# Two PSUM banks exchanged, and the order of splits, tap sums and decay weights moved, in the groups of a state space mixer

**Profile.** One profiled execution on the slowest core, in us unless ns is written; L12 is line 12 of the kernel. 1 busy time (PEld: TensorE's weight loads), 2 busy tenths in 40 slices (PEclk: granted clock), 3 DMA queues, 4 the chain that ended last, 5 costly groups with the idle time before them and its releaser, 6 DMA issues.

```text
span 2108.7 us, 26519 instructions
## 1 busy us (share of the span) xinstructions
PE 1973.5 (94%) x9594; PEld 1570.4 (74%) x9594; DVE 1073.6 (51%) x1891; ACT 871.6 (41%) x1734; POOL 173.9 (8%) x137
## 2 busy tenths in 40 slices
PE   8999999979999999899898689999999879989998
PEld 6788887878888887688888577888887655447773
DVE  4675766354444444467676554343446342035643
ACT  5675664243323334366574534233334220114430
POOL 0110120130000012000010040000004000001100
PEclk9999999999999999999999799999999979988999
DMA  5131124323232320412121122232231212210010
GB/s 186 41 100 60 41 87 166 107 72 109 80 119 80 106 94 21 120 51 70 40 80 41 60 96 85 81 111 88 87 112 50 81 53 100 64 40 1 0 40 40
DMA packets 116542, 161.31 MB, mean 76 GB/s; under 512 B 6021, under 2 KB 57059, under 8 KB 116451
## 3 DMA queue, kind: packets, MB, share of 16 engines
q1 hardware_dynamic: 115155, 155.38, 22.2%
q0 software_dynamic: 1296, 4.72, 0.6%
HBM read 157.98 MB, written 2.10 MB: 76 GB/s over the span
## 4 chain that ended last, share of the span: by engine, by line
PE 82%; DVE 9%; ACT 5%; issue 2%; DVEq 1%; ACTq 1%; DMA 0%; SPq 0%; POOLq 0%; POOL 0%
PE psum L885 42%; PE psum L660 8%; PE psum L986 7%; PE psum L1141 4%; PE psum L625 4%; PE psum L848 3%; PE psum L1222 2%; PE psum L1176 2%; PE psum L1018 2%; PE psum L1189 2%; PE psum L965 1%; PE psum L809 1%; DVE z_lo L1782 1%; DVE w_lo L1992 1%; ACT fT L1279 1%
## 5 line engine op out<-in xcount | busy, mean ns | idle before, releaser
L1992 DVE TENSOR_TENSOR w_lo<-slot,w_hi 128x512 fp32r<-128x512 f32 x304 | 214.0, 719 | 377.4 <-ACT w_hi L1448 377.4
L1448 ACT CAST w_hi<-slot 128x512 fp32r<-128x512 f32 x304 | 183.7, 619 | 447.0 <-PE psum L885 446.3
L885 PE MATMUL psum<-f_hi,w_hi 128*128 128x512 f32 (+1 forms) x576 | 214.4, 372 | 21.4 <-issue 8.5
L885 PE MATMUL psum<-f_lo,w_hi 128*128 128x512 f32 (+1 forms) x576 | 213.5, 371 | 0.0
L885 PE MATMUL psum<-f_hi,w_lo 128*128 128x512 f32 (+1 forms) x576 | 213.2, 370 | 0.0
L885 PE MATMUL psum<-w_hi,hid_hi 128*128 128x512 f32 x512 | 199.5, 390 | 0.0
L885 PE MATMUL psum<-w_hi,hid_lo 128*128 128x512 f32 x512 | 199.2, 389 | 0.0
L885 PE MATMUL psum<-w_lo,hid_hi 128*128 128x512 f32 x512 | 199.2, 389 | 0.0
L885 PEld LDWEIGHTS psum<-f_hi,w_hi 128*128 128x128 f32 x576 | 111.7, 194 | 40.3 <-issue 8.9
L625 PE MATMUL psum<-con,arena 128*128 128x128 f32 (+2 forms) x710 | 106.2, 288 | 23.3 <-ACT arena L1695 8.2
L885 PEld LDWEIGHTS psum<-f_lo,w_hi 128*128 128x128 f32 x576 | 111.9, 194 | 17.4
(11 more groups left out here) (309 smaller groups left out, 4115.3 us busy)
## 6 DMA issues: line engine op xcount, KB each, us to landing
slot<-in_w_mlp SPq DMA_DIRECT2D x128, 512.0 KB, 5.4
slot<-in_w_ssd SPq DMA_DIRECT2D x32, 512.0 KB, 5.5
slot<-in_w_hgrn SPq DMA_DIRECT2D x32, 512.0 KB, 6.6
slot<-in_w_ssd_out SPq DMA_DIRECT2D x16, 512.0 KB, 6.1
slot<-in_w_gate SPq DMA_DIRECT2D x16, 512.0 KB, 5.3
gb<-in_w_ssd SPq DMA_DIRECT2D x8, 512.0 KB, 8.3
slot<-in_w_hgrn_out SPq DMA_DIRECT2D x8, 512.0 KB, 5.2
slot<-in_w_mla SPq DMA_DIRECT2D x8, 512.0 KB, 5.5
```

What stands on the lines that cost most here:

```text
L885: m = pe.matmul(psum[:, bank[c], cols or slice(0, HALF)], a, m_, start=opens and k == 0 and n_pass == 0, stop=closes and k == KD - 1 and n ...
L1448: act.copy(w_hi[:, k, :], as_k(slot_of(stage, n))[:, k, :]).then_inc(high_made, 1)
L1992: dve.tensor_tensor(w_lo[:, k, :], as_k(slot_of(stage, n))[:, k, :], w_hi[:, k, :].bitcast(F32), ALU.subtract).then_inc(low_made, 1)
```

**Starting point.**

| measure | value |
|---|---|
| median of three runs | 2110.53 us (2110.49 to 2115.14) |
| profiled execution, own time | 2110.53 us |
| profiled execution, span of the trace | 2108.7 us |
| TensorE busy | 1973.5 us, 94% |
| VectorE busy | 1073.6 us, 51% |
| ScalarE busy | 871.6 us, 41% |
| GpSimd busy | 173.9 us, 8% |
| chain that ended last | TensorE 82%, VectorE 9%, ScalarE 5% |
| mean granted TensorE clock | 0.967 of full speed |

**Task.**

```python
def ssd_mixer(u, w_in, conv_w, conv_b, dt_bias, a_log, d_skip, norm_w, w_out):
    zxbcdt = u @ w_in
    z, xbc, dt = jnp.split(zxbcdt, [SSD_D_INNER, SSD_D_INNER + SSD_CONV_DIM], axis=-1)
    xbc = jax.nn.silu(causal_depthwise_conv(xbc, conv_w, conv_b))      # 4 taps
    xs, bm, cm = jnp.split(xbc, [SSD_D_INNER, SSD_D_INNER + SSD_BC_DIM], axis=-1)
    ...
    xdt = xs * dt[..., None]
    a_cs = jnp.cumsum(da, axis=2)
    decay = segsum_exp(jnp.moveaxis(da, 2, -1))
    cb = jnp.einsum('bclgn,bcsgn->bcgls', cm, bm)
    y_diag = jnp.einsum('bcgls,bcgrls,bcsgrp->bclgrp', cb, decay, xdt)
    ...
    y = y_diag + y_off + d_skip.astype(jnp.float32).reshape(g_, r_)[:, :, None] * xs
    y = y.reshape(bsz, seq, SSD_D_INNER) * jax.nn.silu(z.astype(jnp.float32))
    ...
```

**Modification.** In the table of banks, the turned block xt(1) and the spread sums of head 5 exchange banks 4 and 5. On ScalarE the casts of the next group's B and C weights move from after the copy of xt(2) to before the decay of head 4. On VectorE the weights of heads 0 to 3 come before the taps of the last block of x instead of after them, and the low parts of the next group's B and C weights come before the weights of head 4 instead of after the scaling of xt(2). The last group has no next B and C.

```diff
--- before.py
+++ after.py
@@ -350,7 +350,7 @@
             banks.stage(f"ssd{g}", [("B", 0), ("C", 1), (("x", 0), 2), (("acs", 0), 4), (("acs", 1), 5)]
                         + [(("yt", c), (6, 7, 0, 1)[c]) for c in range(NT) if g] + [(("x", 1), 3), (("acs", 2), 6), (("acs", 3), 7),
                            (("x", 2), 0), ("CB", 4), ("BT", 5), (("xt", 0), 6), (("x", 3), 1), (("acs", 4), 7),
-                           (("xt", 1), 5), (("acs", 5), 4), (("z", 0), 2), (("xt", 2), 6), (("acs", 6), 7), (("z", 1), 3),
+                           (("xt", 1), 4), (("acs", 5), 5), (("z", 0), 2), (("xt", 2), 6), (("acs", 6), 7), (("z", 1), 3),
                            (("xt", 3), 4), (("acs", 7), 5), (("z", 2), 0), (("z", 3), 1), (("st", 0), 6), (("st", 1), 7),
                            (("st", 2), 4), (("yd", 0), 5), (("yd", 1), 6), (("yo", 1), 7), (("yd", 2), 2), (("yo", 2), 4),
                            (("yd", 3), 3), (("yo", 3), 0 if last else 1)])
@@ -1392,11 +1392,11 @@
                 conv_start(5, ("x", 3), 4 * g + 3)
                 x_out(1)
                 silu(5, ("x", 3), cv[:, 2, :])
+                if g + 1 < S_GROUPS:
+                    ssd_high(g + 1, "bc")
                 exp_diff(4)
                 exp_diff(5)
                 x_out(2)
-                if g + 1 < S_GROUPS:
-                    ssd_high(g + 1, "bc")
                 exp_diff(6)
                 x_out(3)
                 exp_diff(7)
@@ -1881,15 +1881,15 @@
                     .then_inc(bank_free[b], 1)
                 dve.drain()
                 x_dt(0)
-                taps(5, ("x", 3), 4 * g + 3)
                 for j in range(4):
                     weights(j)
+                taps(5, ("x", 3), 4 * g + 3)
                 x_dt(1)
+                if g + 1 < S_GROUPS:
+                    ssd_low(g + 1, "bc")
                 weights(4)
                 weights(5)
                 x_dt(2)
-                if g + 1 < S_GROUPS:
-                    ssd_low(g + 1, "bc")
                 weights(6)
                 x_dt(3)
                 weights(7)
```

**Outcome.** The edit cost 1.0% of the run time.

The changed kernel takes 2135.6 us (median of 4 runs, 2133.95 to 2136.93) against 2112.84 us of the kernel before in the same comparison. The ratio is 1.0105, 95% interval 1.0084 to 1.0127, which is 22.2 us more (17.7 to 26.8); the medians alone differ by 22.8 us. The profiled executions differ by 21.9 us of span, 2130.6 against 2108.7 us, and the mean granted clock is 0.965 against 0.967.

The account below looks back on a forecast made before the run. TensorE, nearly without pause in the first mixer, was to wait at sums(6): 2.3 + 2.2 + 0.85 - 1.5 = 3.85 us in groups 0 to 2, 1.65 in group 3, sum 13.2. Forecast 2123.0 us, 8 in 10 between 2117.0 and 2127.0.

Parts of the forecast that it names:

- 3.85 us of new wait: Before z(1) in groups 0 to 2, at sums(6): taps 2.3, casts 2.2, weights beside GpSimd 0.85, less 1.5 us to spare.
- 1.65 us in the last: New wait before z(1) in group 3, which has no next casts of B and C.
- the price of the pause: TensorE after the wait at sums(6): the forecast counted new wait only and named no clock loss in z(1).
- The term for the weights: VectorE's four weights just after x_dt(0), beside GpSimd's product: 1.06 us instead of 0.62 for one, estimated 0.85 us for four.
- The exchange of the banks: xt(1) goes behind the wait for line 1880: under half a microsecond, ahead of sums(6) and inside the sum.
- 2.3 + 0.85 = 3.15: Taps waiting for four weights, 2.5 us less 0.2 idled, plus 0.85 us for weights slowed beside GpSimd's product.
- the 13.2 us of the forecast: New wait before z(1) over the first mixer's four groups: 3.85 us in groups 0 to 2, 1.65 in group 3.
- nothing is given back later: After the waits in the first mixer: later z tiles keep TensorE full, so none of the loss is recovered.
- about 1.5 us late for nothing: Slack at sums(6): in the group shown, head 4's read ends at 224.9 us and TensorE arrives near 226.4.

**Why the prediction was right about the wait and wrong about its cost.**

The main cause of the 22.2 us is one wait: TensorE stands still before the spread sums of head 6 until ScalarE has read head 4 out of the same PSUM bank, 13.2 us in four groups, and after the three longest pauses its clock is at half for part of the next tile, some 5.8 us more. With these sums moved to another bank, and all else of the change left in, the kernel took 2118.42 us instead of 2135.6.

- That the loss would come from this bank, by way of the taps, the silu and the casts that now precede head 4, was right. The prediction added up 3.85 us of new wait in each of three groups and 1.65 us in the last, 13.2 us in all, and gave the range 2117 to 2127 around 2123.0 (its sum on 2110.53 gives 2123.7); the measured time lies above the range. That the pauses add up to 13.2 us as well is luck: the forecast meant the whole delay at this place, and that was 15.2 us, as is shown below.
- The step that failed is the price of the pause: the prediction put what TensorE loses after it at nothing and let it go on at its earlier pace. z(1), the tile made right after the pause, took 7.10, 6.76 and 7.75 us after pauses of 3.8 us, at a granted clock of 0.76, 0.81 and 0.70, and 5.55 us at 1.00 after the pause of 1.75 us in group 3. With the casts and low parts of the next B and C put back in their old places every pause was 1.75 us and no z(1) was slow. The trace of the kernel before had already shown what pauses of this length do, in the stage behind the first mixer (waits of TensorE from 424 to 446 us, then four of its stages):

```profile
PE psum L885 <- issue: 4.1, 1, 4.1
PE psum L885 <- DVE rn L2028: 3.8, 1, 3.8
```

```profile
418.00:424.00 6.00, 6.00 (x32) 5.03 (x32) 3.11 (x8) 4.04 (x10) 5.29 (x3) 1.00 0.00 0
432.00:436.00 4.00, 0.98 (x3) 0.72 (x3) 4.00 (x5) 1.59 (x3) 1.18 (x1) 0.52 0.00 0
440.00:444.00 4.00, 4.00 (x27) 4.00 (x26) 1.33 (x4) 3.45 (x10) 2.17 (x1) 0.70 0.96 349
444.00:448.00 4.00, 4.00 (x35) 4.00 (x35) 3.16 (x1) 0.59 (x1) 3.62 (x4) 1.00 0.44 159
```

The clock is full ahead of the pauses and at half behind them; the matmuls of 256 columns then start 0.21 us apart, and 0.12 us apart once it is full again.

- The Trainium skill, page "TensorE: Matmul & The Clock Gate", section "What's actually happening", says that a gate passes only a part of the clock's pulses, set by how busy TensorE has been of late, at 1.2 or 2.4 GHz. The trace agrees: 0.50 and 1.00 are the levels inside the slow tile of group 2.
- The term for the weights was mis-sized. The prediction added 0.85 us for GpSimd's products to the 2.5 us of the four weights alone; the four took 4.19 us, so 1.7 us more. With GpSimd's first product held back until they were written they took 2.49 us, which shows the cause.
- The Trainium skill, page "GPSIMD Engine Reference", section "Specifications", says that GpSimd's SBUF interfaces are shared with VectorE, with contention for VectorE instructions of two SBUF inputs. The trace agrees: the weights read two SBUF tiles and went from 2.49 to 4.19 us, while the taps, which read PSUM and one tile, took 2.40 us beside the products before the change.
- The exchange of the banks was taken to be inside the sum, and it was. It makes TensorE reach the sums of head 6 0.5 us later, which shortens the pause by as much: 0.5 us and a pause of 3.83 us make a delay of 4.33 us a group where 3.85 was forecast, and 2.25 us where 1.65 was forecast in the last group. What was missing is the weights' term: from the scaling of xt(0) to the silu of the last block of x it took 7.14 us in group 2 where it had taken 3.30, 3.84 us more, and 2.3 + 0.85 = 3.15 was forecast. The exchange is left by itself where the pause is gone: with the taps put back ahead of the weights the step to the last group, which has no casts, took 77.45 us against 76.94.
- So the 13.2 us of the forecast became 15.2 us of pauses and exchange; 0.8 us more go to the transposes that are now made in two pieces, and 5.8 us to the clock. That nothing is given back later was right to within half a microsecond: these 21.9 us, found inside the four groups, are the difference of the two spans.
- The parts do not add. The weights ahead of the taps alone cost 12.0 us (8.5 to 15.6) and the early casts alone 3.4 us (1.3 to 5.5), each with the exchange in it; together they cost 22.2. Head 4 could be about 1.5 us late for nothing, and each part alone had that for itself; and only both together made the pauses long enough to cost clock every time.

**What to carry to other kernels.**

Before an instruction is moved ahead of another on an engine that TensorE depends on, follow the PSUM bank that the later one frees to the next user of it, and count the slack there once for all delays together. A pause of several microseconds on TensorE is priced at its length and at what the next matmuls lose at half clock, which the profile's granted clock shows elsewhere in the same kernel. When only a bank carries the wait, another bank that is free by then takes it away without touching the order: here that was worth 17 to 19 of 22 us.

**What the runs showed of the hardware that was not expected.**

The clock did not answer to the pause's length alone. In the profiled executions of the changed kernel and of its four variants it fell after pauses of 3.8 us in three cases of three, and after 1.75 us in none of five; after pauses of 2.08 to 2.29 us it fell in three of eight, and the same place in the group did both (with GpSimd's product held back, 2.09 and 2.14 us without a fall, 2.08 us with one). The loss varied too: behind pauses of 3.82 to 3.83 us in one execution, z(1) took 6.76 to 7.75 us. The Trainium skill, page "TensorE: Matmul & The Clock Gate", section "What's actually happening", says that the count of slow matmuls varies from run to run for one kernel. The trace agrees in kind: here the slow stretch varied from group to group of one execution.

Four VectorE products of two SBUF tiles of 128x512 took 2.49 us alone, 0.62 us each, and 4.19 us beside GpSimd's products, 1.05 us each on average.
